# One RG-LRU scan over four tiles and the samples, in two parts between the gate evictions

### Which function is being tuned?

```python
def rglru(xc, r, i, lam, h0):
    log_a = R_C * r * jax.nn.log_sigmoid(lam.astype(jnp.float32))
    a = jnp.exp(log_a)
    bx = jnp.sqrt(-jnp.expm1(2.0 * log_a)) * (i * xc)
    ...
    h = Bc + A * h0[:, None]          # h[t] = a[t] h[t-1] + bx[t], h[-1] = h0
    return h, h[:, -1]
...
o_r = hr * jax.nn.gelu(ry)
...
mix = (g3[:, :, 0] * (o_gla @ wb[:GLA_V])
       + g3[:, :, 1] * (o_m @ wb[GLA_V:GLA_V + M_WIDTH])
       + g3[:, :, 2] * (o_r @ wb[GLA_V + M_WIDTH:]))
x = (x.astype(f32) + mix @ p['w_out'].astype(f32)).astype(dt)
```

### What does the change do?

The scan runs over `rg_r` and `rg_t` of all four tiles, prompt and sample, as one row of 2064 columns. For that ScalarE (`rgz`) folds the sample's stored state into the first sample column and sets the decay to zero at the first column of every tile and of every sample. The VectorE work is split in `rgu` (after the fourth gate tile, as before) and `rgh` (after the fifth gate tile's eviction); the multiplications of four tiles become single instructions or pairs. The product with the RG-LRU gate (`gfin` 2) moves behind the first mixture. ScalarE copies the last states (`oh`) at the first branch product, and issues the stores of the states at the fourth, not after the fifth gate tile.

```diff
-    "gate3": [("mst", 0), ("rgh", 0), ("sigm", 0), ("sigm", 1)], "gate4": [("gfin", 2), ("states_out", 0)],
+    "gate3": [("mst", 0), ("rgu", 0), ("sigm", 0), ("sigm", 1)], "gate4": [("rgz", 0), ("rgh", 0)],
...
+            def rgz(_):
+                act.wait_ge(s("rg_h"), 1)
+                for i in range(4):
+                    ins = func(rg_t[:, i, SEQ:SEQ + 1], rg_r[:, i, SEQ:SEQ + 1], ACT.Identity, scale=par_("h0", i),
+                               bias=rg_t[:, i, SEQ:SEQ + 1])
+                then(ins)
+                func(rg_r[:, :, 0:SEQ + 1:SEQ], rg_r[:, :, 0:SEQ + 1:SEQ], ACT.Copy, scale=0.0).then_inc(s("rg_h"), 1)
...
-                act.wait_ge(s("oh"), 1)
+                act.wait_ge(s("rg_h"), 4)
                 act.dma_start(io["o_h"], oh[:]).then_inc(s("out"), 16)
...
+                if what == "br" and i == 0:
+                    act.wait_ge(s("rg_h"), 3)
+                    func(oh[:], rg_i[:, :, SEQ - 1:T:LS], ACT.Copy).then_inc(s("rg_h"), 1)
                 if what == "br" and i == 2:
                     sigm(2)
+                if what == "br" and i == 3:
+                    states_out(0)
...
-                for i in range(4):
-                    ins = v.tensor_tensor(rg_i[:, i, :], rg_i[:, i, :], xc[:, i, :], ALU.mult)
-                then(ins)
-                for i in range(4):
-                    ins = v.tensor_tensor(rg_i[:, i, :], rg_i[:, i, :], valid[:], ALU.mult)
-                then(ins)
-
-            def rgh(_):
+                then(v.tensor_tensor(rg_i[:], rg_i[:], xc[:], ALU.mult))
+                then(v.tensor_tensor(rg_i[:], rg_i[:], over(valid[:], 4), ALU.mult))
+
+            def rgu(_):
                 dve.wait_ge(s("rg_a"), 1)
-                for i in range(4):
-                    dve.wait_ge(s("rg_sqrt"), i + 1)
-                    ins = v.scalar_tensor_tensor(out=rg_t[:, i, :], in0=rg_r[:, i, :], scalar=1.0, in1=rg_t[:, i, :],
+                for q in range(2):
+                    dve.wait_ge(s("rg_sqrt"), 2 * q + 2)
+                    t = slice(2 * q, 2 * q + 2)
+                    ins = v.scalar_tensor_tensor(out=rg_t[:, t, :], in0=rg_r[:, t, :], scalar=1.0, in1=rg_t[:, t, :],
                                                  op0=ALU.add, op1=ALU.mult)
                 then(ins)
-                for i in range(4):
-                    ins = v.tensor_tensor(rg_t[:, i, :], rg_t[:, i, :], rg_i[:, i, :], ALU.mult)
-                then(ins)
-                for i in range(4):
-                    v.tensor_tensor_scan(rg_i[:, i, 0:SEQ], rg_r[:, i, 0:SEQ], rg_t[:, i, 0:SEQ], 0.0, ALU.mult, ALU.add)
-                    ins = v.tensor_tensor_scan(rg_i[:, i, sample], rg_r[:, i, sample], rg_t[:, i, sample], par_("h0", i),
-                                               ALU.mult, ALU.add)
-                then(ins)
-                v.tensor_copy(oh[:], rg_i[:, :, SEQ - 1:T:LS]).then_inc(s("oh"), 1)
+                v.tensor_tensor(rg_t[:], rg_t[:], rg_i[:], ALU.mult).then_inc(s("rg_h"), 1)
+
+            def rgh(_):
+                dve.wait_ge(s("rg_h"), 2)
+                then(v.tensor_tensor_scan(rg_i[:].rearrange("p i t -> p (i t)"), rg_r[:].rearrange("p i t -> p (i t)"),
+                                          rg_t[:].rearrange("p i t -> p (i t)"), 0.0, ALU.mult, ALU.add))
+                dve.nop().then_inc(s("rg_h"), 1)
...
+                if b == 2:                      # in gfin
+                    dve.wait_ge(s("rg_h"), 4)
...
                 if what == "br":
                     mixture(i)
+                    if i == 0:
+                        gfin(2)
```

More of the change, by code:

```diff
@@ L1066, in _ @@
                     "go": go, "gnorm": gnorm, "mconv": mconv, "mown": mown, "mtok": mtok, "mC": mC,
-                    "mnum": mnum, "mnorm": mnorm, "rgc": rgc, "rgg": rgg, "rgx": rgx, "acts": acts, "sigm": sigm,
-                    "states_out": states_out})
+                    "mnum": mnum, "mnorm": mnorm, "rgc": rgc, "rgg": rgg, "rgx": rgx, "rgz": rgz, "acts": acts, "sigm": sigm})
             def square(h, name, col):
@@ L1493, in _ @@
                     "gkt": gkt, "mrowt": mrowt, "gS": gS, "gnorm": gnorm, "gstate": gstate, "mconv": mconv, "rgc": rgc,
-                    "mown": mown, "mtok": mtok, "mC": mC, "mnum": mnum, "mnorm": mnorm, "rgx": rgx, "rgh": rgh, "mst": mst,
+                    "mown": mown, "mtok": mtok, "mC": mC, "mnum": mnum, "mnorm": mnorm, "rgx": rgx, "rgu": rgu, "rgh": rgh, "mst": mst,
                     "gfin": gfin})
```

### What does the profiler show before the change?

How to read it: one execution, slowest core, us unless ns; L and a number is a source line. 1 busy time by engine, 2 the same in 40 slices (tenths; PEclk the granted TensorE clock), 3 DMA queues, 4 the chain that set the end, 5 groups by cost and what they waited for, 6 DMA issues and landing times.

```text
span 420.7 us, 5061 instructions; the slowest of 8 cores (413.6 to 420.7 us)
## 1 busy us (share of the span) xinstructions
PE 362.3 (86%) x1796; PEld 244.8 (58%) x1796; DVE 268.6 (64%) x445; ACT 226.3 (54%) x356; POOL 186.4 (44%) x106
## 2 busy tenths in 40 slices
PE   5969999939999999989999769577998878779972
PEld 4758987638999997754544235234454444345640
DVE  2694137981358724679858977866377676787921
ACT  2336285221445325538689427373795767758821
POOL 0559440071225122422700549558665665734670
PEclk9969899969999999999999959998899999988987
DMA  7992130230123116585677999999699999878500
GB/s 192 307 291 89 51 150 2 76 111 14 56 95 101 51 51 190 156 296 202 240 241 235 296 312 260 301 340 332 194 298 327 291 300 278 271 232 274 176 9 26
DMA packets 22832, 81.14 MB, mean 193 GB/s; under 512 B 2888, under 2 KB 3160, under 8 KB 22738
## 3 DMA queue, kind: packets, MB, share of 16 engines
q1 hardware_dynamic: 21344, 76.32, 56.9%
q0 software_dynamic: 880, 3.69, 3.3%
q10 hardware_dynamic: 584, 0.82, 0.5%
HBM read 79.63 MB, written 1.19 MB: 192 GB/s over the span
## 4 chain that ended last, share of the span: by engine, by line
PE 46%; DVE 21%; ACT 12%; DMA 9%; issue 7%; POOL 2%; SPq 1%; DVEq 0%; ACTq 0%
PE ps L510 37%; DMA raw<-w 7%; ACT whi L861 6%; DMA xr<-x 3%; ACT ps L1088 2%; DVE xr L1197 2%; POOL wlo L436 2%; PE ps L710 1%; DVE xg L1603 1%; PE ps L524 1%; DVE rg_i L1458 1%; DVE rg_i L1457 1%; PE ps L640 1%; PE ps L694 1%; DVE hm L1431 1%
## 5 line engine op out<-in xcount | busy, mean ns | idle before, releaser
L436 POOL TENSOR_TENSOR wlo<-raw,whi 128x1024 fp32r<-128x1024 f32 x66 | 169.4, 2580 | 194.2 <-ACT whi L861 194.2
L861 ACT ACTIVATE whi<-raw 128x1024 fp32r<-128x1024 f32 x112 | 115.2, 1053 | 58.0 <-PE ps L510 28.3
L436 DVE TENSOR_TENSOR wlo<-raw,whi 128x1024 fp32r<-128x1024 f32 x46 | 79.5, 1741 | 24.6 <-ACT whi L861 22.6
L510 PE MATMUL ps<-xnh,whi 128*128 128x258 f32 x176 | 39.3, 307 | 11.3 <-DVEq L1222 6.3
L510 PE MATMUL ps<-xnl,whi 128*128 128x258 f32 x176 | 37.4, 296 | 0.0
L510 PE MATMUL ps<-xnh,wlo 128*128 128x258 f32 x176 | 37.3, 295 | 0.0
L510 PEld LDWEIGHTS ps<-xnh,whi 128*128 128x128 f32 x176 | 29.6, 205 | 13.0 <-DVEq L1222 6.7
L510 PE MATMUL ps<-whi,xnh 128*70 128x512 f32 (+3 forms) x88 | 34.1, 388 | 1.5 <-DVE wlo L436 1.4
L510 PE MATMUL ps<-wlo,xnh 128*70 128x512 f32 (+3 forms) x88 | 33.8, 384 | 0.0
L510 PE MATMUL ps<-whi,xnl 128*70 128x512 f32 (+3 forms) x88 | 33.7, 383 | 0.0
L510 PE MATMUL ps<-whi,xn2h 128*70 128x512 f32 x66 | 30.5, 462 | 0.9 <-DVE xn2l L1574 0.9
(11 more groups left out here) (349 smaller groups left out, 629.8 us busy)
## 6 DMA issues: line engine op xcount, KB each, us to landing
raw<-w SPq DMA_DIRECT2D x139, 512.0 KB, 5.8
xr<-x SPq DMA_DIRECT2D x4, 516.0 KB, 8.2
gates<-bgate POOLq DMA_DIRECT2D x1, 840.0 KB, 9.1
wm<-wm POOLq DMA_DIRECT2D x1, 768.0 KB, 12.6
o_C<-cno ACTq DMA_DIRECT2D x1, 516.0 KB
bd<-bd POOLq DMA_DIRECT2D x1, 512.0 KB, 15.5
con<-con SPq DMA_DIRECT2D x1, 455.5 KB, 11.1
xo<-xo POOLq DMA_DIRECT2D x1, 280.0 KB, 8.9
```

Of the source, the lines that this page charges most:

```text
L436: eng.tensor_tensor(wlo[SLOT[u]], raw[SLOT[u]], whi[:, PLACE[u] % HS].bitcast(F32), ALU.subtract)\
L510: ins = mm(*args, **flags)
L861: func(whi[:, j % HS], raw[SLOT[u]], ACT.Copy).then_inc(s("hi"), 1)
```

### How fast was the old version?

| what | value |
|---|---|
| time, median of 3 | 420.93 us (419.68 to 421.04) |
| the profiled execution's own time | 422.49 us |
| its span on the slowest core (core 6) | 420.7 us (cores 413.6 to 420.7) |
| TensorE busy | 362.3 us, 86% |
| VectorE busy | 268.6 us, 64% |
| ScalarE busy | 226.3 us, 54% |
| GpSimd busy | 186.4 us, 44% |
| DMA | 81.14 MB, mean 193 GB/s |
| chain that ended last | PE 46%, DVE 21%, ACT 12%, DMA 9%, issue 7% |

### Did it help?

The kernel now needs 0.96% more time.

The changed kernel takes 425.24 us, the median of 4 runs (425.2 to 425.48); the kernel before took 420.72 us beside it (419.68 to 421.04). The ratio is 1.0096, interval 1.006 to 1.0133: slower by 4.5 us, where 419.6 us was forecast and the range ended at 422.8 us.

A forecast was written before the change was run, and what follows sets the result against it. VectorE was taken to set the end between the last two gate tiles. Of 4 us won at TensorE the loads give back about 2.7 us, leaving 1.3 us: 419.6 us, range 416.0 to 422.8.

The forecast's parts named there:

- TensorE goes on 4 us earlier: Last gate tiles: with the eviction ahead of the scan, TensorE resumes near 242 us, 4 us earlier.
- One scan takes about 4.9 us, ending at 248: VectorE after the eviction: one 2064-column scan of about 4.9 us, from about 243 to 248 us, longer if GpSimd holds it.
- Behind the scan come a remainder, an eviction, a mixture and the product: VectorE work after the scan, putting the third branch's input at about 252 us.
- about 2.7 us given back by the loads: Output projection's loads: they give back about 2.7 us of the 4 us won at TensorE, leaving 1.3 us.
- The third branch's input is ready at 252 us instead of 247: RG-LRU product: input ready about 252 us, before near 247; output projection's loads wait for exactly this.
- The stores of the states load that stretch: State stores move from 240 us into the stretch of the output projection's loads; no separate size given.
- The strongest way to the other side: Scan waits for GpSimd, input reaches loads 1.5 to 2 us later, state stores beside them: 422.7 us; slower overall: chance 0.22.

### Why was the prediction wrong?

The change made the kernel 4.5 us slower (425.24 against 420.72 us, ratio 1.0096, interval 1.006 to 1.0133). The main cause is the scan's new place. In the old place it runs where VectorE has little else to do: after the change VectorE idles 8.1 us there, until ScalarE has rounded a weight tile that the DMA brings, and only then computes that tile's remainder (the subtraction that makes `wlo`), evicts the fifth gate tile and runs the scan, 5.4 to 6.0 us, ahead of a remainder, an eviction and a mixture that TensorE needs. Two kernels that differ in this place alone (with ScalarE's small steps and the state copy, which go with the scan) took 420.46 us with the scan in the old place and 424.59 us in the new, 4.1 us more; both do the RG-LRU product behind the fifth gate tile's eviction and ahead of the next remainder, and both issue GpSimd's three loads from ScalarE. Against the kernel before the ratios are 0.9995 (0.9965 to 1.0025) and 1.0081 (1.0047 to 1.0115): in the new place nearly the whole loss stays although the other two parts are put right. TensorE's waits agree: its waits for this eviction and for the mixtures add up to 5.0 to 5.3 us on every core with the scan in the old place and to 7.3 to 8.5 us in the new, 2.8 us more in the mean, and the mean spans of the cores differ by 2.8 us as well (415.1 and 417.85 us). The place is not the only cause: with scan and product put back, but GpSimd's load issues left where they were, the kernel still took 423.26 us.

Point by point:

- *TensorE goes on 4 us earlier, because the eviction stands ahead of the scan.* Right in kind, too large in size. On the core that was read, core 6, the eviction started at 240.4 instead of 245.3 us, but TensorE had stopped earlier too (at 236.6 instead of 239.2 us), and its wait fell only from 6.8 to 4.5 us. That core was the slowest one before. In the mean over the cores the eviction came at 240.5 instead of 242.15 us, 1.7 us earlier, and the wait fell from 5.5 to 4.4 us: 1.1 us won, since the eviction still follows the rounding of a weight tile. The term was sized on one core.
- *One scan takes about 4.9 us, ending at 248.* It took 4.46 us alone and 5.4 to 6.0 us where a GpSimd remainder ran at its start; on the core read it was 5.83 us and ended at 247.0. Near enough. But there was little for a shorter scan to save: of the 11.5 us of the eight scans and their copy (232.7 to 244.2 us), 7.3 us lay ahead of 240.0 us, when the weight tile that VectorE needed next was rounded. With the one scan in the same place, 4.46 us, the product behind the eviction as before and GpSimd's load issues out of the way, the time was 420.46 us beside 420.97 before, no measurable difference: TensorE's wait for the eviction fell from 5.5 to 3.9 us in the mean, but on five cores it waited 2.0 to 2.2 us for a mixture instead. The DMA engines were busy almost without a gap then (a share of 0.99 to 1.03 from 230 to 282 us on the core read); whether they leave anything to win was not tested.
- *Behind the scan come a remainder, an eviction, a mixture and the product.* This list was right, and it had no price for TensorE. This is the step that failed. The sum was 4 us won at TensorE's wait for the eviction less about 2.7 us given back by the loads, and held no wait of TensorE for the mixtures, which now stand behind the scan. Before, the mixtures waited for TensorE (2.6 and 0.8 us of idle VectorE); after, TensorE waits 7.0 us for the second on every core. With the product moved ahead of the first mixture it waits 3.8 to 6.9 us for the first instead, and the kernel takes 424.41 us. In the mean over the cores TensorE's waits for the eviction and the mixtures went from 5.5 to 11.9 us.
- *The third branch's input is ready at 252 us instead of 247, and the loads for the output projection wait for it.* It was ready at 257.8 us. The product's first step took 1.82 us instead of 0.43, and its cast of 280 columns 6.0 us instead of 0.31, because it met GpSimd's work in its new place. The queue of weight loads stood 10.9 us for it (10.6 to 11.7 us over the cores) and the DMA engines lost 2.9 us of transfer time between 240 and 264 us, where the loads were forecast to give back 2.7 us of the gain. The direction was right and the delay twice as long as forecast (10.6 instead of 5 us). The reading of the kernel before was not: there these loads did not wait for the input, which was ready at 247.2 us while the queue, held by buffers that TensorE still read, came to the first of them at 252.3 us. The product's late place is not the main cause all the same: with the product right behind the scan the cast takes 0.31 us again and the mean span of the cores falls from 420.4 to 418.2 us, yet the slowest core's time falls only from 425.24 to 424.41 us.
- *The stores of the states load that stretch.* They cost nothing that can be measured: put back alone, the kernel took 425.32 us.
- *The strongest way to the other side: GpSimd holds the scan, the third branch's input reaches the loads 1.5 to 2 us later than before, 422.7 us.* GpSimd did hold VectorE, about 1 to 1.5 us at the scan and 5.7 us at the cast. The first of these loads was issued 5.6 us later than before (257.8 instead of 252.3 us), and the time came out 2.5 us above that case.

In mean span, where the kernel before has about 415.6 us, the loss goes away thus, step by step: changed kernel +4.8 us; product put right behind the scan +2.6; scan in its old place too +0.4; GpSimd's load issues out of the way as well -0.5 us. In another order the parts come out otherwise: with only the load issues moved it was +3.2 us. So in the mean the product's place counts about as much as the scan's; in the time of the slowest core the scan's place is what keeps the loss.

The Trainium skill, "SBUF — State Buffer", section "Who interferes with whom", says that a VectorE operation in a two-port mode, which a cast can enter, contends with GpSimd, that a VectorE operation with two inputs in SBUF contends with a GpSimd instruction that reads SBUF, and that the one issued first keeps the shared ports for its whole instruction. The traces agree where one remainder is ahead: the cast took 2.37 us instead of 0.31 beside a remainder of about 2.5 us, and the mixtures, which have one input in PSUM, took 0.67 to 0.69 us in every row read. Around GpSimd's load issues the measured hold was longer than one instruction: the cast of 6.0 us outlasted two GpSimd remainders.

Three things stay open. The slowest core stands about 3 to 5.4 us above the mean of the cores in the profiled executions read, a different core from kernel to kernel, and what decides that was not found; so the 2.2 us that the product's place costs in the mean shows only as 0.8 us in the time, less than the intervals resolve. In the kernel with scan and product put back and the load issues left on GpSimd, the cores line up with the long holds of VectorE (411.7 to 414.7 us without one, 418.5 to 422.8 us with one), but in the kernel before core 4 has a hold of 7.45 us and spans 415.2 us. That VectorE's 8.1 us of idle time are set by the landing of a weight tile was read from the trace (they end with that tile's rounding); an earlier load was not tried. And why some VectorE operations near GpSimd's load issues are held so long, and others not, was not found.

### What carries over to other kernels?

Before long work is moved behind a short operation that another engine waits for, look at what the first engine does in the place that is left: if it idles there, the work was nearly free, and its new place must be priced by what is waited for behind it, not by the wait that it frees. Read the gain over all cores, not on the slowest alone, and as a change of the wait, not of a start time (here the short operation started 5 us earlier on that core and 1.7 us in the mean, and the wait for it fell by 2.3 and 1.1 us). And where VectorE and GpSimd share work, look at what GpSimd does at the new time of every short VectorE operation on the path.

### What did the runs show of the hardware?

Some VectorE operations with their inputs in SBUF that started while GpSimd issued its three loads (1.6 us together) stayed held until the GpSimd remainders behind the issues were done, so through several GpSimd instructions: 6.0 us for a cast of 0.31 us and 6.16 us for the same written as a two-input maximum, each on all 8 cores, and 6.70 us for a remainder of 1.2 us. With the load issues moved to ScalarE the cast took 2.37 us, though GpSimd then did three remainders in a row (7.58 us). But a start inside the issues does not always bring the hold: in the kernel before, remainders that started inside them or up to 0.04 us ahead took 1.23 us on seven cores. Nor does the hold need one: on core 4 of the kernel before, a remainder that started 0.7 us behind the issues was held through all three GpSimd remainders. VectorE's, then GpSimd's timeline of that core:

```profile
251.75 7.45 DVE L436 TENSOR_TENSOR wlo<-raw,whi 128x1024 fp32r<-128x1024 f32 x1 [0.56 <-ACT whi L861]
```

```profile
251.03 7.07 POOL L436 TENSOR_TENSOR wlo<-raw,whi 128x1024 fp32r<-128x1024 f32 x3
```

What decides between a held and a free operation there stays open.

A scan of 2064 columns takes 4.46 us alone, a little less than four of 512 columns (1.21 us each in the records, 1.14 us from the start of one to the start of the next operation).

After each long stall of TensorE read on core 6 (4.5 to 7.0 us) the matmuls start 0.43 us apart for some microseconds and then 0.23 us: the granted clock of these stretches is 0.50 in the records, the lower of the two levels (1.2 of 2.4 GHz). The kernel before had one such stretch here, at 246 to 252 us, with 14 matmuls; the changed one has two, from 241.1 and from 259.65 us, with 11 and 8. By 0.20 us for each of the five more, the lower clock adds about 1 us to this stage on core 6, an estimate.
